# Dummy products of the identity ahead of the turned probabilities in five late attention steps

## What was changed

In steps 10, 13, 14, 15 and 16, TensorE issues three products of the identity with 512 columns of constants into PSUM bank 6, behind the step's scores (step 16 has none) and ahead of its turned probabilities. From step 13 on they come behind a wait for the third job's reading of bank 6. Nothing reads their result. No other engine's program changes.

```diff
                 last.then_inc(sem("scores_done"), 1)
+
+            def keep_busy(s):
+
+                if s > 10:
+                    pe.wait_ge(sem("job_out"), 3)
+                keep_clock(6, 3)
 
             def turn_probs(s):
                 pe.wait_ge(sem("att_ready"), s + 1)
...
                 if s < NS:
                     scores(s)
+                if s == 10 or s >= 13:
+                    keep_busy(s)
                 if s == NS:
                     turn_probs(NS - 2)
                     values(NS - 3)
```

## The program it belongs to

```python
def block(qb):
    s = jnp.einsum('bqhnd,bkhnd->nbhqk', qb, k).astype(jnp.float32) * scale
    p = jax.nn.softmax(s, axis=-1)
    a = p[0] - lam_full * p[1]
    return jnp.einsum('bhqk,bkhe->bqhe', a.astype(v.dtype), v)
...
o = o * lax.rsqrt(jnp.mean(jnp.square(o), axis=-1, keepdims=True) + LN_EPS)
o = o * subln.astype(jnp.float32) * (1.0 - lam_init)
return o.reshape(B, Lq, D_MODEL).astype(q.dtype) @ wo
```

## The kernel as it stood

| | us |
|---|---|
| median of 3 runs | 1250.11 |
| lowest, highest | 1246.59, 1251.18 |
| the profiled execution's own time | 1251.67 |
| its span | 1249.8 |
| TensorE (PE) busy | 1139.6 (91%) |
| VectorE (DVE) busy | 357.7 (29%) |
| ScalarE (ACT) busy | 165.4 (13%) |
| mean granted TensorE clock | 0.975 |
| share of the ending chain: PE, DVE, DMA | 70%, 14%, 11% |

### One profiled run, no edit

How to read it: one execution, slowest core, us unless ns; L and a number is a source line. 1 busy time by engine, 2 the same in 40 slices (tenths; PEclk the granted TensorE clock), 3 DMA queues, 4 the chain that set the end, 5 groups by cost and what they waited for, 6 DMA issues and landing times.

```text
span 1249.8 us, 12318 instructions
## 1 busy us (share of the span) xinstructions
PE 1139.6 (91%) x5288; PEld 510.1 (41%) x5288; DVE 357.7 (29%) x729; ACT 165.4 (13%) x398; POOL 15.9 (1%) x28
## 2 busy tenths in 40 slices
PE   8995998888999999999999898899999999999995
PEld 3552464535444334333333336543333334333331
DVE  1458889764111112111111104211111111111113
ACT  1110223524100001000000003301000000100000
POOL 0000000000000000000000001000000000000000
PEclk9997999789999999999999999899999999999998
DMA  9997596937799999999999999799999999999993
GB/s 395 403 337 256 216 329 268 394 145 303 318 429 427 428 428 427 428 427 427 427 428 428 427 420 426 311 428 427 427 429 428 427 427 428 427 427 428 428 427 156
DMA packets 37273, 480.17 MB, mean 384 GB/s; under 512 B 4704, under 2 KB 5984, under 8 KB 8032
## 3 DMA queue, kind: packets, MB, share of 16 engines
q1 hardware_dynamic: 33280, 434.96, 82.7%
q0 software_dynamic: 2880, 41.94, 8.9%
q10 hardware_dynamic: 1056, 2.43, 0.6%
HBM read 476.18 MB, written 1.05 MB: 382 GB/s over the span
## 4 chain that ended last, share of the span: by engine, by line
PE 70%; DVE 14%; DMA 11%; issue 3%; ACT 2%; SPq 0%; DVEq 0%; POOLq 0%
PE ps L862 51%; DMA ring<-in_mod_w 7%; PE ps L854 5%; PE ps L870 5%; DMA ring<-in_moe_wu 3%; DVE ring L1271 3%; PE ps L722 2%; DVE work L1594 2%; DVE modp L1271 1%; DVE work L1598 1%; PE ps L878 1%; DVE extra L1271 1%; DVE small L1391 1%; PE ps L622 1%; PE ps L538 1%
## 5 line engine op out<-in xcount | busy, mean ns | idle before, releaser
L862 PE MATMUL ps<-ring,tra 128*64 128x512 f32 x2048 | 446.7, 594 | 2.2 <-ACT tra L1149 1.1
L862 PEld LDWEIGHTS ps<-ring,tra 128*64 128x64 f32 x2048 | 145.9, 137 | 298.1 <-issue 294.0
L862 PE MATMUL ps<-ring,work 128*64 128x512 f32 x1024 | 228.5, 598 | 29.2 <-DVE work L1594 29.2
L862 PEld LDWEIGHTS ps<-ring,work 128*64 128x64 f32 x1024 | 83.2, 137 | 153.8 <-issue 117.4
L1589 DVE TENSOR_TENSOR work<-ps,work 128x512 f32<-128x512 f32 x32 | 22.1, 692 | 277.8 <-ACT work L1156 277.8
L1156 ACT ACTIVATE work<-ps 128x512 f32<-128x512 f32 x32 | 19.1, 597 | 535.1 <-PE ps L862 535.1
L870 PE MATMUL ps<-work,extra 64*128 64x512 f32 x256 | 63.6, 615 | 21.0 <-DVE work L1598 21.0
L1149 ACT ACTIVATE tra<-ps,cols 128x128 f32<-128x128 f32 x128 | 48.2, 456 | 245.3 <-PE ps L854 245.3
L854 PEld LDWEIGHTS ps<-extra,xn 128*128 128x128 f32 x512 | 63.8, 203 | 25.7 <-issue 22.7
L1592 DVE TENSOR_TENSOR work<-work,ps 128x512 f32<-128x512 f32 x32 | 22.0, 688 | 181.4 <-PE ps L862 181.4
L854 PE MATMUL ps<-extra,xn 128*128 128x128 f32 x512 | 69.5, 293 | 2.7 <-DVE extra L1502 2.7
(11 more groups left out here) (186 smaller groups left out, 752.4 us busy)
## 6 DMA issues: line engine op xcount, KB each, us to landing
ring<-in_moe_wg SPq DMA_DIRECT2D x64, 2048.0 KB, 25.0
ring<-in_moe_wu SPq DMA_DIRECT2D x64, 2048.0 KB, 23.4
ring<-in_moe_wd SPq DMA_DIRECT2D x64, 2048.0 KB, 23.1
ring<-in_mod_w POOLq DMA_DIRECT2D x20, 2048.0 KB, 9.6
ring<-in_mod_w SPq DMA_DIRECT2D x4, 2048.0 KB, 18.4
ring<-in_attn_wqkv SPq DMA_DIRECT2D x4, 2048.0 KB, 13.8
ring<-in_attn_wo SPq DMA_DIRECT2D x2, 2048.0 KB, 10.6
ring<-in_tokens SPq DMA_DIRECT2D x2, 1024.0 KB, 16.2
```

The costliest lines, as they stand in the source:

```text
L862: last = mm(ps[SLOTS * h:SLOTS * h + SLOTS, b, :], lhs(k0 + k), w[:, k, h * NB:(h + 1) * NB], start=(k0 + k == 0), stop=(k0 + k == KT - 1) ...
```

## Timing with the edit

The edit cost 0.8% of the run time.

| | before | after |
|---|---|---|
| median, us | 1248.95 (6 runs) | 1260.07 (6 runs) |
| lowest, highest, us | 1246.59, 1251.18 | 1258.20, 1262.40 |
| profiled execution: own time, span, us | 1251.67, 1249.8 | 1259.62, 1257.8 |
| TensorE records (matmul, weight load) | 5288, 5288 | 5318, 5318 |

The change makes the kernel slower: ratio after to before 1.008, 95% interval 1.0066 to 1.0094, some 10 us; between the medians it is 11.1 us. The forecast was 1252.5 us in a range of 1248.5 to 1256. The executions of the kernel before lie in two groups (of 24 taken for the experiments, 10 between 1244.49 and 1246.63 us at a mean granted clock of 0.979 to 0.983 and 14 between 1248.33 and 1250.64 us at 0.975 to 0.977), so a median can move by some 3 us with the share of either.

The account below looks back on a forecast made before the run. The late steps were taken as bound by a three-engine loop with TensorE close to full. Four groups, 7.1 us, less 2.9 us of gaps and 1.6 us from the clock, gave 1250.1 + 2.6 = 1252.7; expected 1252.5 us, range 1248.5 to 1256.

Parts of the forecast that it names:

- What bounds the late steps: Steps 13 to 16: a three-engine loop sets the end, TensorE close to full, idling only 0.92 us and 1.98 us.
- The dummies of step 10 cost nothing: Step 10: three products fall into a 3.11 us gap while VectorE is busy until 223 us; counted as 0.
- The price of three dummies: Steps 13 to 16: a product takes 592 ns, three 1.78 us, four groups 7.1 us; gaps take 2.9 us of it.
- The clock's return: Late attention steps: a full clock instead of 0.66 speeds up turns and values and gives back about 1.6 us.
- The clock behind the wait for the heads' norm: After the last values: the wait stays, so the clock falls to about 0.57 at 255 to 260 us, giving nothing back.
- The delay reaches the end whole: After attention: experts and their ring move along with its end, so the 2.6 us delay is added whole to 1250.1.
- The way to slower that the prediction named: Late steps: clock falls despite dummies, each up to 1.22 us, loop loses about 7 us: 1257 us; slower had chance 0.06.

## Looking back

### Why the prediction was wrong

**The main cause.** The change costs some 10 us (ratio 1.008) by two nearly equal parts. The dummies of steps 13 to 16 stand on the path of a stage where TensorE sets the pace, and lengthen it by 5.8 us (17.34 us to 23.13 us from step 13's scores to the last values). And the 60 instructions that they add to TensorE's stream move all the code behind them, and with the code in that position TensorE stands idle for 5.53 us (before: 0.26 us) at the boundary between the layers, in no wait that the profile shows; that costs 5.2 us there. With dummies shrunk to one column, and the same 60 instructions, the kernel took 1252.84 us (before, on the same chip: 1248.59 us) and the gap was 5.75 us; with 256 instructions added instead of 60 the gap was 0.26 us, and the time 1246.06 us with small dummies and 1253.77 us with full ones. So the gap follows the position of the code, in the three positions that were tried, and neither the dummies' time nor the number of instructions.

**What bounds the late steps: right.** The prediction said that TensorE is close to full there and that its only idle times, 0.92 us and 1.98 us, would be filled and the rest go onto the path. After, TensorE has no idle time from step 13's scores to step 16's second turn.

**The dummies of step 10 cost nothing: right.** Made small, with all else equal, they left the time at 1254.44 us against 1253.77 us, and the stretch from step 10's scores to step 13's at 20.13 us against 20.41 us. In the kernel after, their group fills what had been a gap of 3.11 us and leaves 0.33 us of it, while VectorE works at its sums until 220.8 us in that profile.

**The price of three dummies: mis-sized, and the first step that failed.** The prediction took 592 ns for a product, the duration of one record, and 1.78 us for three. But a product of the identity with 512 columns in float32 leaves two matmul records, which overlap; six records took 2.84 us in the timeline, and 2.77 us on the ending chain. Four groups are 11.1 us and not 7.1 us. Less the idle 2.9 us and the clock's forecast 1.6 us that is 6.6 us; measured are 5.8 us. From the start of each group to the start of the turn behind it, where the records' overlap doesn't count twice, the four are 10.6 us; with what the clock gave back (1.3 us, below) that makes 6.4 us, and the other 0.6 us isn't placed. The trace before would have shown it: its own four dummies at the layer boundary were eight records in 3.67 us, 0.92 us each. The duration of one pipelined record is no price, and records are not calls; the span of a group divided by its calls is the price.

**The clock's return: right in kind.** The granted clock was 1.00 at 245 to 250 us, where it had been 0.66 before, and a turn and the values took 0.60 us and 1.06 us instead of 0.96 us and 1.92 us. From step 16's first turn to the end of the last values it was 5.16 us instead of 6.43 us, so 1.3 us came back and not the forecast 1.6 us. The clock behind the wait for the heads' norm fell all the same, to 0.50 at 260 to 265 us, as forecast.

**The delay reaches the end whole: right, but it was not all, and this is the second step that failed.** The forecast ended its sum with the attention. Nothing in it asked what 60 more instructions do to TensorE's code: that term was put at nothing without a reason, and it measured 5.2 us, nearly half of the loss. The way to slower that the prediction named was a low clock in spite of the dummies, and 1257 us. It was not the one that came: the clock was full, and the time higher still. Its sum doesn't follow from its own price either: twelve products of up to 1.22 us are 14.6 us, less the idle 2.9 us 11.7 us and not 7 us.

**How the gap comes about, as far as it is seen.** At this place TensorE's code jumps over a block that is not entered. The instruction queue that the profile calls q8 moved 0.72 MB in 44 transfers, before and after, so 16 KB each, for TensorE's 10576 records before: 240 of them to a transfer, and its waits and branches on top. With 256 records added it moved one transfer more. Transfers, MB and share, before and then in the kernel with full dummies and 256 added:

```profile
q8 instruction: 44, 0.72, 0.2%
```

```profile
q8 instruction: 45, 0.74, 0.2%
```

In the kernel after, one of these transfers runs between 761.5 and 762.0 us, inside the gap (759.11 to 764.64 us); in the kernel with 60 small records it runs between 756.5 and 757.0 us, inside its gap (753.80 to 759.55 us). In the kernel before it comes between 757.0 and 757.5 us, when TensorE has been at work again since 755.19 us, and so it is in the three kernels with 256 added. Counted from the end of the last scatter it comes 2 to 3.2 us later in all six kernels. So the transfer's moment doesn't tell them apart; what does is whether TensorE works on ahead of it or starts only some 3 us behind it. Nor does the traffic of the other queues tell them apart: the DMA share was 0.99 to 1.03 between 755 and 765 us in all six.

The Trainium skill, page Runtime: NRT & Kernel Launch, section Instruction fetch mechanics, says that engines fetch code in blocks of 16 KB, 256 instructions, in sequence, and that a taken branch whose target isn't in the window waits until the target's block is fetched. The trace agrees on the size of a transfer (0.72 MB in 44), and the runs agree that 256 more instructions restore the state before. That the code behind the jump is what TensorE waited for is inferred from this: no row shows which instructions a transfer holds. Nor was it tried how far the code can be moved before the gap comes. And a jump need not cost: TensorE makes the same kind of jump behind the experts of layer 1, and there its next record starts 0.1 us after the last scatter in all six kernels (1237.11 to 1237.22 us before, 1245.13 to 1245.25 us after).

**What is not settled.** The price of the code's position is 5.2 to 5.3 us in the traces, 6.8 us (small dummies) and 6.3 us (full dummies) between medians, and 4.2 to 4.5 us by ratios to the kernel before; the median of the change itself comes from other runs than those of the experiments. The two parts together are 11.0 us in the traces, against 10.0 us by the ratio and 11.1 us between the medians. Medians are the weaker measure here, because executions of one kernel differ by up to 6 us (1244.49 to 1250.64 us in 24 of the kernel before) and one median can lie low in that spread and the other high. Full dummies against small ones in the same code position are 7.2 and 7.7 us between medians and 7.0 us in the late steps of the traces (23.13 against 16.14 us); that is more than 5.8 us, because the small ones shorten these steps by 1.2 us against the kernel before.

### What to carry to other kernels

Added instructions can cost twice: for their time, and for where they put the code behind them, if a branch follows on the same engine (here one of two such jumps took 5.5 us in one position of the code and 0.3 us in two others). Look for an "issue" gap behind the branches, and test it by padding until as many instructions are added as one transfer holds (here 256 of TensorE, four to each float32 product). A dummy product belongs only into idle time that no later work of the same engine needs; in step 10 three were free, in steps 13 to 16 the four groups took 10.6 us where TensorE had been idle for 2.9 us. Take the price of a product from the span of a group of them divided by the calls in the program, never from one record's duration.

### What the runs showed of the hardware that was not expected

A gap of 5.5 us on TensorE at a layer boundary came or went with nothing but small products 540 us earlier (5.75 us with 60 added records, 0.26 us with 256).

Dummies need not be long to go with a full clock in the late steps. With the small ones (six records in 0.35 us each time) the window of the kernel with 60 added records reads:

```profile
245.00:250.00 5.00, 4.05 (x29) 3.07 (x27) 0.02 (x1) 2.53 (x12) 0.00 (x0) 1.00 0.99 421
```

where the kernel before had 0.66, and both kernels with small dummies took 16.14 us from step 13's scores to the last values, 1.2 us less than before. Part of that was given back at the projection: from the turn of the heads to the bias row in the middle of the projection it was 12.1 us there (252.99 to 265.06 us) and 11.8 us before (255.33 to 267.12 us). Why the clock stayed up with so little work stays open; the whole time of the better one of them (ratio 0.9992, 0.9976 to 1.0008) does not differ from that of the kernel before.
